# Attention results turned by a transposing DMA instead of PE matmuls with the identity

**Trace summary.** One profiled execution on the slowest core, in us unless ns is written; L12 is line 12 of the kernel. 1 busy time (PEld: TensorE's weight loads), 2 busy tenths in 40 slices (PEclk: granted clock), 3 DMA queues, 4 the chain that ended last, 5 costly groups with the idle time before them and its releaser, 6 DMA issues.

```text
span 1922.4 us, 32412 instructions; the slowest of 8 cores (1916.2 to 1922.4 us)
## 1 busy us (share of the span) xinstructions
PE 1853.3 (96%) x11802; PEld 1052.3 (55%) x11802; DVE 619.9 (32%) x1588; ACT 563.9 (29%) x948; POOL 279.0 (15%) x355
## 2 busy tenths in 40 slices
PE   4999999999999999999999999999999999999998
PEld 2444465585585576564445555555444444444687
DVE  5330014555554555663113222333011111111225
ACT  4321215655655655553211111000110000111013
POOL 1101102212212212221111111111111111111200
PEclk9999999999999999999999999999999999999999
DMA  9926634324324324457656565665656565656973
GB/s 221 219 42 73 69 40 49 42 43 49 42 43 49 42 43 49 64 67 89 85 67 87 66 85 70 78 76 69 85 66 86 68 82 72 80 74 97 237 105 154
DMA packets 250552, 155.02 MB, mean 81 GB/s; under 512 B 44960, under 2 KB 242976, under 8 KB 247200
## 3 DMA queue, kind: packets, MB, share of 16 engines
q0 software_dynamic: 235760, 109.58, 48.0%
q1 hardware_dynamic: 14640, 43.38, 7.4%
HBM read 253.92 MB, written 8.59 MB: 137 GB/s over the span
## 4 chain that ended last, share of the span: by engine, by line
PE 93%; DVE 2%; issue 2%; DMA 1%; ACT 1%; POOL 1%; SPq 0%; DVEq 0%; ACTq 0%; POOLq 0%
PE psum L398 92%; PE psum L409 1%; DMA sb_R<-xctx 1%; DVE sb_hT L815 1%; DMA sb_keep<-sel 0%; DVE sb_KV L1016 0%; POOL sb_pan L1120 0%; ACT sb_pT L728 0%; DVE sb_R L806 0%; POOL sb_pT L1129 0%; ACT sb_oc L707 0%; POOL sb_ex L1137 0%; SPq L1184 0%; DVE sb_pT L971 0%; DVE sb_KV L981 0%
## 5 line engine op out<-in xcount | busy, mean ns | idle before, releaser
L398 PE MATMUL psum<-sb_hT,sb_pan 128*128 128x512 bf16 (+2 forms) x4096 | 877.5, 364 | 10.4 <-DVE sb_hT L815 7.6
L398 PEld LDWEIGHTS psum<-sb_hT,sb_pan 128*128 128x128 bf16 x4096 | 399.4, 98 | 400.6 <-issue 18.8
L398 PE MATMUL psum<-sb_hT,sb_KV 128*128 128x512 bf16 (+2 forms) x2048 | 407.8, 360 | 0.0
L398 PE MATMUL psum<-sb_R,sb_KV 128*128 128x512 bf16 (+1 forms) x1328 | 319.8, 349 | 3.1 <-ACT sb_pT L728 1.2
L398 PEld LDWEIGHTS psum<-sb_hT,sb_KV 128*128 128x128 bf16 x2048 | 199.9, 98 | 200.9
L648 ACT ACTIVATE sb_KV<-psum,sb_cA 128x512 f32<-128x512 f32 (+2 forms) x144 | 92.5, 642 | 689.6 <-PE psum L398 689.5
L728 ACT ACTIVATE sb_pT<-psum 128x512 bf16<-128x512 f32 x392 | 233.7, 597 | 206.3 <-PE psum L398 204.6
L1120 POOL DMA_DIRECT2D sb_pan<-w_in x116 | 102.0, 886 | 556.7 <-PE psum L398 521.5
L398 PE MATMUL psum<-sb_KV,sb_pT 128*128 128x129 bf16 x1728 | 169.9, 221 | 7.7 <-DVE sb_pT L971 4.7
L398 PEld LDWEIGHTS psum<-sb_KV,sb_pT 128*128 128x128 bf16 x1728 | 131.4, 98 | 72.3 <-issue 15.5
L398 PEld LDWEIGHTS psum<-sb_R,sb_KV 128*128 128x128 bf16 x1328 | 129.9, 98 | 71.9 <-issue 5.2
(11 more groups left out here) (101 smaller groups left out, 1030.6 us busy)
## 6 DMA issues: line engine op xcount, KB each, us to landing
sb_pan<-w_in POOLq DMA_DIRECT2D x82, 512.0 KB, 8.6
sb_KV<-w_in POOLq DMA_DIRECT2D x54, 512.0 KB, 8.5
sb_R<-xctx SPq DMA_DIRECT2D x8, 1024.0 KB, 9.0
sb_KV<-xctx SPq DMA_DIRECT2D x8, 1024.0 KB, 14.5
sb_pan<-w_in POOLq DMA_DIRECT2D x32, 256.0 KB, 8.7
sb_pan<-p_conv POOLq DMA_DIRECT2D x16, 512.0 KB, 8.2
sb_KV<-p_attn POOLq DMA_DIRECT2D x16, 512.0 KB, 8.2
sb_hT<-xctx SPq DMA_DIRECT2D x8, 1024.0 KB, 14.6
```

Source lines behind the costliest of these rows:

```text
L398: return pe.matmul(out, lhsT=lhsT, rhs=rhs, start=start, stop=stop, skip_group_check=True)
```

**Old kernel.**

| What | Value |
|---|---|
| time, median of 3 runs | 1923.01 us (1922.28 to 1923.3) |
| the profiled execution's own time, its span | 1923.97 us, 1922.4 us |
| spans of the 8 cores | 1916.2 to 1922.4 us |
| granted clock of PE, by core | 0.992 to 0.994 |
| PE busy (matmuls) | 1853.3 us, 96% |
| DVE, ACT, POOL busy | 619.9, 563.9, 279.0 us |
| chain that ended last | PE 93%, DVE 2%, issue 2%, DMA 1%, ACT 1%, POOL 1% |
| DMA: SP's queue (q1), POOL's queue (q0), share of 16 engines | 7.4%, 48.0% |
| ACT copies to `oT` (L734) | x32, 18.9 us busy, mean 591 ns, 9.2 us idle before |

**Reference program.**

```python
o_cmp, p_cmp = compressed_attention(q, kcb, vcb)
idx = select_blocks(p_cmp, S)                      # top 8 blocks of 64 keys
o_sel = selected_attention(q, kv(ks), kv(vs), idx)
o_win = window_attention(q, kv(kw), kv(vw))        # last 512 keys
gb = jax.nn.sigmoid(g_nsa).reshape(B, S, 3, G, h, 1)
o_attn = (gb[:, :, 0] * o_cmp + gb[:, :, 1] * o_sel + gb[:, :, 2] * o_win).reshape(B, S, ATTN_WIDTH)
y_attn = (o_attn * jax.nn.silu(z_attn)) @ p_attn
y_conv = (short_conv(u, c_b, c_c, conv_w, conv_b) * jax.nn.silu(z_conv)) @ p_conv
gm = jax.nn.sigmoid(g_merge).reshape(B, S, N_BRANCHES, D)
y = gm[:, :, 0] * y_attn + gm[:, :, 1] * y_conv
return x + y @ w_o
```

**Change tried.** SP gets a function `turned(u)`: after DVE's last write of a unit's result it issues one transposing DMA from `obf` to `oT`, both in SBUF. The matmuls, the copies and their turns in the ring go. DVE's next write of `obf`, and its first product with `oT` after the attention, wait for these DMAs. SP's loop over the units that select becomes a loop over all units.

```diff
-        def results_at(u, j):
-            return u > 0 and j == (3 if n_items[u] <= 8 else 4)
...
-            ring += [("o", u - 1)] * results_at(u, j)
             ring += [("c1", u + 1)] * cmp_values_at(u, j)
-        ring.append(("o", 31))
...
-            def results(u):
-                ps = ring_bank(("o", u))
-                pe.wait_ge(s_fs, FN * (u + 1))
-                for h in range(4):
-                    t = mm(ps[:, h * 128:(h + 1) * 128], obf[:, h * 128:(h + 1) * 128], ident, True, True)
-                t.then_inc(s_sc, 1)
...
-                if results_at(u, j):
-                    results(u - 1)
...
             for n, i in enumerate(of_seg("za")):
                 if n == 1:
                     pe.wait_ge(s_fw, FN * 32)
-                if n == 2:
-                    results(31)
                 if n == 3:
                     pe.wait_ge(s_sa, len(ring))
+                if n == 6:
+                    pe.wait_ge(s_fs, FN * 32)
...
-            def o_copy(u):
-                g, qt = divmod(u, 8)
-                n = ring_no["o", u]
-                act.wait_ge(s_sc, n + 1)
-                act.activation(out=oT[:, 4 * g:4 * g + 4, qt * 128:(qt + 1) * 128],
-                               in_=psb[n % 2][:, 0:512].rearrange("p (h q) -> p h q", h=4),
-                               func=AF.Identity).then_inc(s_sa, 1)
...
                         dve.wait_ge(s_fw, FN * (u + 1))
                         if u:
-                            dve.wait_ge(s_sc, ring_no["o", u - 1] + 1)
+                            dve.wait_ge(d_turn, 16 * u)
...
                 if n == 0:
-                    dve.wait_ge(s_sa, len(ring))
+                    dve.wait_ge(d_turn, 16 * 32)
...
-            for n, u in enumerate(chosen):
+            def turned(u):
+                g, qt = divmod(u, 8)
+                sp.wait_ge(s_fs, FN * (u + 1))
+                sp.dma_start_transpose(out=oT[:, 4 * g:4 * g + 4, qt * 128:(qt + 1) * 128], in_=obf[:]).then_inc(d_turn, 16)
+
+            def kept(u):
+                n = chosen.index(u)
                 par, tiles = u % 2, 2 * (u % 8) + 1
...
+            for u in range(32):
+                if u:
+                    turned(u - 1)
+                if selects(u + 1):
+                    kept(u + 1)
+            turned(31)
```

More of the change, by code:

```diff
@@ L289, in build_program @@
         s_fs, s_fw = sem("s_fs"), sem("s_fw")
-        s_msk, d_sel = sem("s_msk"), sem("d_sel")
+        s_msk, d_sel, d_turn = sem("s_msk"), sem("d_sel"), sem("d_turn")
         d_keep = [sem("d_keep%d" % i) for i in range(2)]
@@ L749, in act_program @@
                     cmp_copy(u + 1, "c0", 0, 3)
-                if results_at(u, j):
-                    o_copy(u - 1)
                 for i in filled(u, j):
@@ L760, in act_program @@
                     cmp_copy(u + 1, "c1", 3, 1)
-            o_copy(31)
             for n, i in enumerate(of_seg("za")):
```

**Forecast.** PE was taken to set the pace from about 304 to 888 us. Matmuls of 7.0 us plus about 1.5 of 3.0 us of waits gave 8.5 us less: 1923.0 - 8.5 = 1914.5 us, range 1908 to 1922 us.

**Outcome.** Run time went down by 0.58%.

| | before | changed |
|---|---|---|
| time, median of 4 runs each | 1922.65 us | 1912.67 us |
| ratio, with its 95% interval | | 0.9942 (0.9928 to 0.9956) |
| the profiled execution's own time, its span | 1923.97, 1922.4 us | 1912.48, 1910.9 us |
| spans of the 8 cores | 1916.2 to 1922.4 us | 1905.1 to 1910.9 us |
| granted clock of PE, by core | 0.992 to 0.994 | 0.991 to 0.993 |

The account below looks back on a forecast made before the run.

Parts of the forecast that it names:

- That PE sets the pace: From about 304 to 888 us PE sets the pace; from 450 to 700 us it is busy 244.44 of 250 us.
- The first term: Identity matmuls on PE: 32 groups at 0.22 us of PE's time each, 7.0 us saved.
- The second term: PE's idle time ahead of the identity matmuls, for ACT's copy: 3.0 us in 8 places, about 1.5 us counted as saved.
- 8.5 us: Whole kernel: predicted saving, 7.0 us plus about 1.5 of the 3.0 us, from 1923.0 to 1914.5 us.
- ACT's relief: ACT loses 32 copies, 9.1 us of them spent waiting for PE; counted as nothing, since ACT does not set the pace.
- That the DMAs stay hidden: SP's queue: 32 transfers of 128 KB, each with some 18 us before DVE needs the staging tile; under 10 us stays hidden.
- The 2.8 to 9.0 us that I gave for the masks' stores: SP's queue: mask stores land in 2.8 to 9.0 us, and DVE was held by one for only 1.8 us in total.
- The strongest way to the other side: Transposing transfers of some 20 us hold masks and weight panels; 24 units x 0.7 = 17 us, about 1931 us; slower: 0.08.

Follow-up runs that it names:

- the second measurement: The changed kernel itself, run again unaltered beside the follow-up kernels on one chip, against the kernel before: ratio 0.9953 (0.9937 to 0.9970).

**Why the prediction was right in direction and range, and wrong in one term and silent on another.**

The cause: PE sets the pace of the attention stage, and taking the turning off it freed 15.2 us of its time there, median of 8 cores. Of this 7.1 us was the identity matmuls and 8.1 us was lateness ahead of them, that is, time by which their start came later than the pipeline would have allowed (0.214 us behind the start of a matmul of 512 columns). Some 3 to 5 us came back at other places (15.2 less the 12.0 and 10.2 us by which the stage became shorter in two measurements). The kernel became 10.0 us faster (1922.65 to 1912.67 us, ratio 0.9942, interval 0.9928 to 0.9956).

- That PE sets the pace: right. The kernel before with each identity matmul done twice took 6.2 us longer, 1.0037 (1.0024 to 1.0051), and its attention stage 6.3 us longer, for 7.1 us more of matmuls; so little or nothing of them was hidden.
- The first term, 32 groups of 0.22 us, 7.0 us: right. The 32 groups of four identity matmuls took 7.1 us from start to start, and 7.1 us more when doubled. The Trainium skill, in "VectorE: DVE Perf Modes", section "The three transpose paths", gives 390 ns for TensorE on a 128x128 block and 1309 ns for the DMA. Here the trace lists 218 ns for one block on PE, and a block costs PE 55 ns, because four overlap; a DMA of four blocks lands in 3.3 us at the median, and no run here turns a single block by DMA. The costs in this sum are the 55 ns and, for the DMA, nothing.
- The second term, the wait ahead of them, was mis-sized. I took the 3.0 us in 8 places that the profile's list of idle time gave and counted 1.5 us of it. By starts PE was late ahead of 28 of the 32 groups, by 8.1 us in all. The list counts from the modelled end of the matmul before, 0.17 us later than the moment when the next could have started, so those 8 places hold 4.3 us and not 3.0; and the other 20, 3.8 us together, are not among them, as what the list would count is under 0.13 us at 19 of them. The reason for the wait was read rightly: in the first group ACT's copy of the compressed values out of the bank ended at 309.12 us and the group started at 309.38, 0.37 us late. With the matmuls and the copies kept and only the turn of the 28 late groups moved one item later, the lateness fell from 8.1 to 2.4 us, the attention stage became 3.4 us shorter and the kernel 4.8 us faster, 0.9975 (0.9965 to 0.9986).
- What comes back was missing from the sum. PE now reaches the items whose probabilities DVE must mask earlier, and a mask comes when its own chain (DVE's choice of blocks, four stores to memory, two loads) is done. PE's lateness there went from 7.0 to 9.5 us (8.7 us in the second measurement), and ahead of scores and of compressed values by another 1.1 to 1.3 us. The first measurement has 1.4 us more that is not placed.
- That 8.5 us came near 10.0 is in part luck: 6.6 us too little for the wait ahead of the groups (1.5 against 8.1) and 3 to 5 us too little for what comes back work against each other.
- That ACT's relief counts for nothing: not contradicted, and not shown by itself, as no run took the copies away alone. The attention stage became 3.4 us shorter with the turn moved and 6.3 us longer with the matmuls doubled, both with all copies kept; in sum 9.7 us, where the change gave 10.2 and 12.0 us. If leaving the matmuls out saves as much as doubling them costs, 0.5 to 2.3 us are left, and the moved turn had kept 2.4 us of its lateness. By the kernels' times it is 4.8 and 6.2 against 10.0 us, each uncertain by 2 to 3 us to either side, so a share of that size stays open.
- That the DMAs stay hidden: right as far as the runs can tell. They land in 2.3 to 10.1 us, and the changed kernel without them and without their waits took 0.9943 of the kernel before beside 0.9953 with them; the middle one of the 8 cores took 1908.0 and 1907.9 us. The 2.8 to 9.0 us that I gave for the masks' stores are the landings of their loads, from memory back to SBUF; the point that they have time enough does not hang on it. SP's queue did not hold the masks up: the first store of each followed DVE's write of the chosen blocks by 0.07 us in the kernel before and by 0.1 us, at most 0.5 us, in the changed one. The Trainium skill says in "Advanced Engine Details and Errata", section "X-Bar Transpose (TRN2)", that such DMAs are as fast as plain ones on this chip. The trace agrees as far as it has a plain one of about this size: the masks' loads of 80 to 240 KB, which come from memory, land in 3.7 us at the median and the 128 KB of a transposing one in 3.3 us.
- The strongest way to the other side, slow DMAs that hold up the masks, did not come about. PE's lateness at the masks was 7.0 us before the change, and it grew by as much without the DMAs (to 8.8 us) as with them (to 8.7 us in the same comparison). It grew to 8.9 us as well in the kernel before with only the turn moved.

An example of the lateness that came back, at unit 27 on core 2 of the changed kernel (timeline: start, length, instruction, idle time before and what ended it):

```profile
768.68 0.81 PE L393 MATMUL psum<-sb_hT,sb_pan 128*128 128x512 bf16 x3
771.66 0.43 DVE L945 TENSOR_TENSOR sb_pT<-sb_pT,sb_keep 128x512 bf16<-128x512 bf16 x1 [3.13 <-DMA sb_keep<-sel]
772.23 0.39 PE L393 MATMUL psum<-sb_KV,sb_pT 128*128 128x129 bf16 x4 [2.74 <-DVE sb_pT L945]
```

The kernel before had a wait of 1.8 us for the same DMA on this core. What sets the landing of this one mask (7.5 to 9.3 us, by the run) was not tried; the transposing DMAs are not needed for PE to be late there.

**What to carry to other kernels.**

Where PE sets the pace, cost a small group of matmuls by starts, from the start before the group to the start behind it: that holds the matmuls and the wait for their bank in one number, 0.22 + 0.37 us here where the listed idle time says 0.20. The turn in the ring of two banks cost so much here because only 0.4 us of PE's work (four value matmuls and a score matmul) lay between it and the turn whose bank it needed, and ACT had not yet copied that bank; moving it by one item was worth 3.4 us of the stage and 4.8 us of the time and needs no other engine. And take something off such a sum for the next wait in line, here 3 to 5 of 15 us.

**What the runs showed of the hardware that was not expected.**

A transposing DMA of 128 x 512 bf16 within SBUF occupied SP's queue for 1.2 us at its issue (a mask's load 0.5 us) and landed in 2.3 to 10.1 us, while the DMA engines were busy for 0.46 to 0.63 of the time in the two windows of that stage; it added 544 packets, all under 512 bytes. The share of time that the packets of POOL's queue took did not follow from these DMAs: on the slowest core it was 52.0% and 49.0% in the two measurements of the changed kernel, 48.8% without them, and, in kernels that never had them, 48.0% before and 54.8% with the turn moved.
